# Two passes instead of three for each weight block of the dense gate and up products

**Profile.** The page is one execution under the profiler, slowest core; times in us unless marked ns, Lnnn a source line. Parts: engine busy times, 40 slices in busy tenths (PEclk is TensorE's granted clock), DMA queues, the critical chain, the costliest instruction groups (busy, mean ns, idle before and its releaser), DMA issues.

```text
span 1423.2 us, 20387 instructions
## 1 busy us (share of the span) xinstructions
PE 1388.5 (98%) x7473; PEld 1197.1 (84%) x7473; DVE 1144.5 (80%) x938; ACT 953.7 (67%) x825; POOL 60.0 (4%) x79
## 2 busy tenths in 40 slices
PE   6999999999999999999999999999999999999996
PEld 6997999999997788888888888888888888888885
DVE  5786444447776989988988988898898898889887
ACT  5475434445654777777777777777777777777775
POOL 2011000000000200000000000000000000002000
PEclk9999999999999999999999999999999999999999
DMA  9735555655325899999999999999999999999992
GB/s 280 250 109 189 184 181 192 195 192 160 114 98 197 308 337 397 392 395 392 362 395 377 369 391 387 373 368 395 376 371 394 371 371 386 391 371 389 394 396 107
DMA packets 210232, 437.48 MB, mean 307 GB/s; under 512 B 10792, under 2 KB 58000, under 8 KB 210192
## 3 DMA queue, kind: packets, MB, share of 16 engines
q1 hardware_dynamic: 205776, 423.28, 82.1%
q0 software_dynamic: 4416, 13.65, 2.7%
HBM read 429.03 MB, written 7.87 MB: 307 GB/s over the span
## 4 chain that ended last, share of the span: by engine, by line
PE 92%; DVE 3%; ACT 2%; DMA 2%; issue 1%; SPq 0%; ACTq 0%; DVEq 0%
PE ps L1248 87%; PE ps L1552 2%; DVE w_lo L802 1%; DMA raw<-in_moe_w_up 1%; DMA raw<-in_w_in 1%; ACT w_hi L529 1%; ACT xn L551 1%; PE ps L1508 0%; DVE xn L809 0%; PE ps L1499 0%; PE ps L1373 0%; PE ps L1409 0%; PE ps L1383 0%; PE ps L1388 0%; DVE resid L840 0%
## 5 line engine op out<-in xcount | busy, mean ns | idle before, releaser
L802 DVE TENSOR_TENSOR w_lo<-raw,w_hi 128x2048 fp32r<-128x2048 f32 x398 | 910.2, 2290 | 150.0 <-ACT w_hi L529 148.8
L529 ACT CAST w_hi<-raw 128x2048 fp32r<-128x2048 f32 x398 | 760.9, 1915 | 212.2 <-PE ps L1248 198.5
L1248 PE MATMUL ps<-w_hi,u_hi 128*128 128x512 f32 (+1 forms) x1056 | 404.6, 383 | 3.4 <-DVE w_lo L802 2.6
L1248 PE MATMUL ps<-w_lo,u_hi 128*128 128x512 f32 (+1 forms) x1056 | 398.5, 377 | 0.0
L1248 PE MATMUL ps<-w_hi,u_lo 128*128 128x512 f32 (+1 forms) x1056 | 397.6, 377 | 0.0
L1248 PE MATMUL ps<-w_hi 128*128 128x512 f32 x1072 | 332.0, 391 | 0.0
L1248 PEld LDWEIGHTS ps<-w_hi,u_hi 128*128 128x128 f32 x1056 | 198.7, 188 | 41.6 <-DVE w_lo L802 6.0
L1248 PEld LDWEIGHTS ps<-w_hi 128*128 128x128 f32 x1072 | 199.4, 188 | 40.3
L1248 PEld LDWEIGHTS ps<-w_lo,u_hi 128*128 128x128 f32 x1056 | 198.8, 188 | 37.7
L1248 PEld LDWEIGHTS ps<-w_hi,u_lo 128*128 128x128 f32 x1056 | 199.0, 188 | 35.0
L1248 PE MATMUL ps<-w_lo,w_hi 128*128 128x512 f32 x536 | 208.7, 389 | 0.0
(11 more groups left out here) (275 smaller groups left out, 739.9 us busy)
## 6 DMA issues: line engine op xcount, KB each, us to landing
raw<-in_moe_w_up SPq DMA_DIRECT2D x112, 1024.0 KB, 8.8
raw<-in_moe_w_down SPq DMA_DIRECT2D x111, 1024.0 KB, 7.8
raw<-in_moe_w_gate SPq DMA_DIRECT2D x110, 1024.0 KB, 8.3
raw<-in_w_in SPq DMA_DIRECT2D x24, 1024.0 KB, 8.1
raw<-in_ffn_w_gate SPq DMA_DIRECT2D x11, 1024.0 KB, 5.3
raw<-in_ffn_w_up SPq DMA_DIRECT2D x11, 1024.0 KB, 5.5
raw<-in_ffn_w_down SPq DMA_DIRECT2D x11, 1024.0 KB, 5.0
raw<-in_w_out SPq DMA_DIRECT2D x8, 1024.0 KB, 4.9
```

Of the source, the lines that this page charges most:

```text
L529: a.copy(w_hi[pair(n)][:, :], raw[raw_of(n)][:, :]).then_inc(hi_done, 1)
L802: v.tensor_tensor(w_lo[pair(n)][:, :], raw[raw_of(n)][:, :], w_hi[pair(n)][:, :].bitcast(F32), ALU.subtract).then_inc(lo_done, 1)
L1248: ins = T.matmul(out_ap, lhsT, rhs, start=first and n == 0, stop=final and n == PASSES - 1)
```

**Timings so far.**

| what | value |
|---|---|
| median of three runs | 1425.36 us (1423.91 to 1427.14) |
| profiled execution, its own time | 1424.77 us |
| its span | 1423.2 us |
| TensorE busy | 1388.5 us, 98% |
| VectorE busy | 1144.5 us, 80% |
| ScalarE busy | 953.7 us, 67% |
| chain that ended last, share of TensorE | 92% |
| mean granted TensorE clock | 0.997 |

**Computes.**

```python
def swiglu(x, w_gate, w_up, w_down):
    return (jax.nn.silu(x @ w_gate) * (x @ w_up)) @ w_down
...
        u = rmsnorm(h, norm_ffn_g[l])
        if l % 2 == 0:
            h = h + swiglu(u, ffn_w_gate[j], ffn_w_up[j], ffn_w_down[j])
```

**Patch.** The high and low halves of the normed input now lie side by side in one tile, so that 512 columns (high, then low) can be moved past one stationary block. For gate and up in the dense layer the high weights pass over both halves at once and the low weights over the high half alone. The two token halves of the product then stand apart in a bank, one bank for each block column, so gate takes banks 0 and 1 and up banks 2 and 3 in every step. ScalarE copies the second half of each bank to SBUF and VectorE adds the first half to it; silu and product then read SBUF. In ScalarE's list the cast of a step's down weights moves behind the copy of its gate half. In the first step the cast and the low split of unit n + 3 move ahead of the hidden block.

```diff
@@ tiles @@
-        u_hi = sb("u_hi", [P, KD, S], F32R)
-        u_lo = sb("u_lo", [P, KD, S], F32R)
+        u_both = sb("u_both", [P, KD, 2, S], F32R)
+        u_hi, u_lo = u_both[:, :, 0, :], u_both[:, :, 1, :]
@@ -681,18 +683,27 @@
 
             def ffn_step(n, par, i, extra, turns, has_down):
 
-                hi(n + 2, extra, turns)
-                act.wait_ge(used, extra + n + 1)
+                def copy_half(out, bank, unit, done):
+                    act.wait_ge(used, extra + (unit + 1))
+                    a.copy(out.rearrange("p (c s) -> p c s", c=2), ps[:, bank:bank + 2, S:2 * S]).then_inc(done, 1)
+
                 if has_down:
                     act.wait_ge(hid_s, i)
-                a.activation(silu_s[:, par, :], ps[:, par, :], ACT.Silu).then_inc(silu_done, 1)
+                copy_half(silu_s[:, par, :], 0, n, gate_copy)
+                hi(n + 2, extra, turns)
+                act.wait_ge(gate_sum, i + 1)
+                a.activation(silu_s[:, par, :], silu_s[:, par, :], ACT.Silu).then_inc(silu_done, 1)
+                if not has_down:
+                    hi(n + 3, extra, turns)
+                copy_half(hid[:, par, :], 2, n + 1, up_copy)
                 if has_down:
                     hi(n + 3, extra, turns)
                 act.wait_ge(hid_s, i + 2)
                 if has_down:
                     act.wait_ge(used, extra + n)
                 a.copy(hid_hi[:, par, :], hid[:, par, :]).then_inc(hT_hi, 1)
-                hi(n + (4 if has_down else 3), extra, turns)
+                if has_down:
+                    hi(n + 4, extra, turns)
 
             ffn_step(FFN0, 0, 0, 0, 0, False)
             with act.Fori(0, FFN_STEPS // 2) as it:
@@ -1030,16 +1041,26 @@
 
             def ffn_step(n, par, i, extra, has_down):
 
+                def add_halves(out, bank, copied, done):
+                    dve.wait_ge(copied, i + 1)
+                    out = out.rearrange("p (c s) -> p c s", c=2)
+                    v.tensor_tensor(out, ps[:, bank:bank + 2, 0:S], out, ALU.add).then_inc(done, 1)
+
+                add_halves(silu_s[:, par, :], 0, gate_copy, gate_sum)
                 lo(n + 2, extra)
-                dve.wait_ge(used, extra + (n + 2))
+                if not has_down:
+                    lo(n + 3, extra)
+                add_halves(hid[:, par, :], 2, up_copy, up_sum)
                 dve.wait_ge(silu_done, i + 1)
-                v.tensor_tensor(hid[:, par, :], silu_s[:, par, :], ps[:, 2 + par, :], ALU.mult).then_inc(hid_s, 1)
+                dve.wait_ge(up_sum, i + 1)
+                v.tensor_tensor(hid[:, par, :], silu_s[:, par, :], hid[:, par, :], ALU.mult).then_inc(hid_s, 1)
                 if has_down:
                     lo(n + 3, extra)
                 dve.wait_ge(hT_hi, i + 1)
                 v.tensor_tensor(hid_lo[:, par, :], hid[:, par, :], hid_hi[:, par, :].bitcast(F32),
                                 ALU.subtract).then_inc(hT_lo, 1)
-                lo(n + (4 if has_down else 3), extra)
+                if has_down:
+                    lo(n + 4, extra)
 
             ffn_step(FFN0, 0, 0, 0, False)
             with dve.Fori(0, FFN_STEPS // 2) as it:
@@ -1310,6 +1331,24 @@
                                      lambda a: w(a)[:, k, c * P:(c + 1) * P], k == 0, k == KD - 1, False)
                 ins.then_inc(used, 1)
 
+            def both_halves(n, bank, extra=0, norm=None):
+
+
+                ready(n, extra)
+                w = split(n, KD)
+                for c in range(2):
+                    for k in range(KD):
+                        if norm is not None and c == 0 and k % 2 == 0:
+                            pe.wait_ge(u_lo_s, 4 * norm + k // 2 + 1)
+                        block = lambda a: w(a)[:, k, c * P:(c + 1) * P]
+                        if k < KD - 1:
+                            T.matmul(ps[:, bank + c, :], block(0), u_both[:, k, :, :], start=k == 0, stop=False)
+                            T.matmul(ps[:, bank + c, 0:S], block(1), u_hi[:, k, :], start=False, stop=False)
+                        else:
+                            T.matmul(ps[:, bank + c, 0:S], block(1), u_hi[:, k, :], start=False, stop=False)
+                            ins = T.matmul(ps[:, bank + c, :], block(0), u_both[:, k, :, :], start=False, stop=True)
+                ins.then_inc(used, 1)
+
             def by_token(n, bank):
 
                 ready(n)
@@ -1460,16 +1499,14 @@
                              parts=final)
 
             def ffn_step(n, par, i, first, extra=0):
-                if not first:
-                    pe.wait_ge(silu_done, i - 1)
-                by_column(n, par, extra)
-                if not first:
-                    pe.wait_ge(hid_s, i)
-                by_column(n + 1, 2 + par, extra)
+                pe.wait_ge(gate_sum, i)
+                both_halves(n, 0, extra)
+                pe.wait_ge(up_sum, i)
+                both_halves(n + 1, 2, extra)
                 down(n + 2, 1 - par, i - 1, first=first, extra=extra)
 
-            by_column(FFN0, 0, norm=1)
-            by_column(FFN0 + 1, 2)
+            both_halves(FFN0, 0, norm=1)
+            both_halves(FFN0 + 1, 2)
             ffn_step(FFN0 + 2, 1, 1, True)
             ffn_step(FFN0 + 5, 0, 2, False)
             with pe.Fori(1, FFN_STEPS // 2) as it:
```

More of the change, by code:

```diff
@@ L271, in hybrid_kernel @@
         yrg_s, yr_hi, yr_lo = sem("y_rg_s"), sem("y_rg_hi"), sem("y_rg_lo")
+        gate_sum, up_sum = sem("gate_halves_added"), sem("up_halves_added")
+        gate_copy, up_copy = sem("gate_half_copied"), sem("up_half_copied")
         silu_done, hid_s, hT_hi, hT_lo = sem("silu_done"), sem("hidden_s"), sem("hidden_hi"), sem("hidden_lo")
```

**Forecast.** TensorE was taken to bound the dense layer, with no idle time. One start saved per block, 0.0125 us over 352 blocks, gave 1425.4 - 4.4 = 1421.0 us, added work costing nothing; range 1418.5 to 1424.5 us.

**Effect.** About level: a run takes 0.18% less time than it did.

| | before | after |
|---|---|---|
| median of 20 runs | 1425.17 us (1422.55 to 1427.14) | 1422.76 us (1421.38 to 1424.20) |
| ratio to before | | 0.9982, 95% interval 0.9975 to 0.9988 |
| span of the profiled execution | 1423.2 us | 1419.9 us |
| granted clock | 0.997 | 0.997 |

The kernel is 2.4 us (0.18%) faster; the interval reaches from 1.7 to 3.6 us. The spans differ by 3.3 us. To see where, take the squares of the norms, four to a norm, which stand at the same places of both programs. First the timeline of ScalarE before the change: the first square of the norm ahead of the dense layer, the last one of the norm after it, and the last one of the norm ahead of the experts.

The account below looks back on a forecast made before the run.

Parts of the forecast that it names:

- What TensorE's time is made of: Dense layer: TensorE sets the pace without idle time, 16.98 us a step; passes priced by starts, 0.120 and 0.2275 us.
- The price of the pair: Dense layer gate and up: 0.360 us becomes 0.3475 per weight block, saving 0.0125 us, over 352 blocks 4.4 us.
- The added copies and adds: Dense layer, per step: two half copies on ScalarE, about 0.60 us each, two adds on VectorE, 0.69 each; no stall expected.
- The forecast chain of copy, cast and low split: Dense layer, from next unit's start: 4.92 us while TensorE is busy 5.56 or 5.46 us; about 0.5 us slack.
- The rival, a half copy as long as a whole cast: Dense layer: copy takes 1.91 us, not 0.49; TensorE waits 16 us in all, about 1437 us; chance of slower 0.08.
- Step one has its casts in time by the same sum: Dense layer, first step: weight casts arrive in time by the 4.92 us chain, so no stall there.

**Why the prediction was right in direction and range, and where its sum failed.**

The time of 1422.76 us lies in the range of 1418.5 to 1424.5, and the kernel became faster as forecast, but by 2.4 us and not by 4.2: little over half. The measured 0.18% also stays within 0.2%, an outcome to which the prediction had given 0.14; it had given 0.78 to more. That the time lies in the range owes something to its width of 6 us, as a term of the sum was wrong by 1.8 us.

**What TensorE's time is made of: right.** The prediction took TensorE as the pace of the dense layer and priced passes by the distance of their starts, 0.120 us for 256 columns and 0.2275 us for 512, and not by their mean durations of 0.28 and 0.39 us, which overlap. By durations three short passes would be 0.85 us and the pair 0.68, a gain of 60 us over 352 blocks; 2.4 were there.

**The price of the pair: the failed step.** The forecast replaced, for each 128x128 block of weights, "three passes of 256 columns (0.360 us) by one of 512 and one of 256 (0.3475 us)". It added two prices, each read in a stream of equal passes. In alternation the pair takes 0.3525 us (eight pairs from 229.08 to 231.90 in the changed kernel), so a block saves 0.0075 us and not 0.0125, and 352 blocks 2.6 us and not 4.4. The main cause of the measured gain is this saved start per block; the main cause of its being smaller than forecast is that the starts of a long pass and the next one lie about 0.235 us apart between short ones, not 0.227, while the short ones give back only 0.003 us (0.117 instead of 0.120). With low weights passed over both halves as well, all passes had 512 columns and stood 0.226 us apart over the same moving tile, so it isn't the tile. With seven long passes and then the eight short ones of a block column put together, eight blocks took 2.79 us instead of 2.82 and the step 16.61 us instead of 16.72; that is 0.37 us below the 16.98 before the change, where the forecast had 0.40.

The trace of the kernel before had the effect already. TensorE's timeline where the long passes of a down unit follow the short ones of the up unit:

```profile
242.32 0.63 PE L1248 MATMUL ps<-w_hi 128*128 128x512 f32 x2
...
243.70 0.62 PE L1248 MATMUL ps<-w_hi 128*128 128x512 f32 x2
...
247.78 0.28 PE L1248 MATMUL ps<-u_hi,w_hi 128*128 128x256 f32 x1
```

The first six passes take 1.38 us, 0.230 each, and the other eighteen 4.08, 0.2267 each. They move other data into other banks than gate and up, and where up and down both had 512 columns, in the run with low weights over both halves, the first down passes stood 0.227 us apart like all others. So what counts is the change of length. The forecast's 0.2275 was the mean of the 24, worked out as a remainder, and hid it. What inside the engine makes a change of length dearer, no run here shows.

The Trainium skill, "TensorE: Matmul & The Clock Gate", section "Wait — 56ns, not 53.3ns?", gives back-to-back starts on the warm array as N / 2.4 GHz plus about 2.5 ns, a fixed cost for each matmul. The traces agree that there is a fixed cost, but it was larger here: two short passes cost 0.240 us and one long pass of as many columns 0.2267, so 0.013 us go with each start. An estimate by the page's 2.5 ns would have put the gain at 352 x 2.5 ns = 0.9 us.

**The added copies and adds cost nothing in the steps: right.** The forecast chain of copy, cast and low split, 4.92 us from the start of the next unit, left about 0.5 us; the trace shows 0.7 us of slack ahead of the down unit, 0.5 ahead of the gate unit, and no wait of TensorE in any of the middle steps. With all the additions kept and 12 of 16 blocks of a unit back in three passes, those passes stood 0.120 us apart as before and the kernel took 1423.30 us.

**The rival, a half copy as long as a whole cast: did not happen.** Copies took 0.59 us and held the cast back 0.48.

**"Step one has its casts in time by the same sum": right, and it mattered.** The change also moved the cast and the low split of the second up weights ahead of the first hidden block. With the old order put back, TensorE waited for the low split of the second up block, started it 1.6 us later, and the kernel took 1424.48 us instead of 1422.76.

**Overlooked: the last step.** In the middle steps the hidden block's low part has the whole next gate and up to arrive. After the last up unit only one down unit stands before it is used. Product, low split of a weight unit and low part follow each other on VectorE as before, but the product now stands behind the copy and the add, and the low split waits for a cast that stands behind the copy. The prediction looked at the middle steps and the first one and not at the last, and so put this at nothing. The timelines of VectorE and TensorE in the changed kernel:

```profile
309.87 2.29 DVE L813 TENSOR_TENSOR w_lo<-raw,w_hi 128x2048 fp32r<-128x2048 f32 x1 [0.32 <-ACT w_hi L531]
312.08 0.69 DVE L1060 TENSOR_TENSOR w_hi<-arena,w_hi 128x512 fp32r<-128x512 f32 x1
```

```profile
312.46 0.39 PE L1269 MATMUL ps<-w_lo,w_hi 128*128 128x512 f32 x1
312.91 0.70 PE L1269 MATMUL ps<-w_hi 128*128 128x512 f32 x2
313.45 0.39 PE L1269 MATMUL ps<-w_lo,w_hi 128*128 128x512 f32 x1
```

The hidden block's low part is there at 312.77, 5.5 us after the last up unit ended (307.24), and the down unit in between takes 5.45. TensorE begins the last down unit at 312.91, 0.45 us after the pass before instead of 0.23, and its first two passes take 0.54 us (to 313.45) instead of 0.46: 0.3 us lost. This is too short to be listed as a wait. Before the change the low part was there 3.8 us after the last up unit. VectorE's and TensorE's timelines:

```profile
313.33 0.69 DVE L1040 TENSOR_TENSOR w_hi<-arena,w_hi 128x512 fp32r<-128x512 f32 x1
```

```profile
310.24 0.63 PE L1248 MATMUL ps<-w_hi 128*128 128x512 f32 x2
...
315.70 0.62 PE L1248 MATMUL ps<-w_hi 128*128 128x512 f32 x2
```

It ended at 314.02, and the last down unit began at 315.70.

Sum after the fact: 4.4 - 1.8 (pairs) - 0.3 (last step) = 2.3 us, against 2.54 in the traces and 2.4 in the medians. The traces give the down units the rest: one of the middle steps takes 5.44 us (223.64 to 229.08) where it took 5.46, as it follows a long pass now, 0.2 us in ten steps.

**What to carry to other kernels.**

In a saturated stream, merging two passes saved only the fixed part of one start (here 0.013 us by the prices of equal passes, of which the alternation left 0.0075), never the duration that the profile prints; read prices from the distance of starts. A price read among equal passes did not hold among unequal ones: look in the trace for a place where the length changes, or allow for a gain of half. When steady steps have room for added work, look at the first and the last step on their own: here the first would have given back 1.6 us of 2.5 without its new order, and the last cost 0.3.

**What the runs showed of the hardware.**

With both kinds of weights passed over 512 columns, passes stood 0.226 us apart. Between passes of 256 they stood about 0.235 us from the next start. Both were at a granted clock of 1.00 in the stretch, the upper level of 2.4 GHz. Passes of 256 columns cost 0.120 us among themselves and about 0.117 between long ones. A run of equal passes settles, but not at once: seven long passes behind a run of short ones averaged 0.230 us, and in the kernel before the first six of a down unit 0.230 and the next eighteen 0.2267.
